# A streaming-encoder step: mLSTM normaliser states turned on TensorE and moved as rows, the sample's x in one DMA

**Trace summary.** The page is one execution under the profiler, slowest core; times in us unless marked ns, Lnnn a source line. Parts: engine busy times, 40 slices in busy tenths (PEclk is TensorE's granted clock), DMA queues, the critical chain, the costliest instruction groups (busy, mean ns, idle before and its releaser), DMA issues.

```text
span 3677.9 us, 26347 instructions
## 1 busy us (share of the span) xinstructions
PE 3095.1 (84%) x9234; PEld 1898.8 (52%) x9234; DVE 2764.1 (75%) x3646; ACT 586.3 (16%) x1534; POOL 1327.7 (36%) x908
## 2 busy tenths in 40 slices
PE   8998697999878189998887644599999999799697
PEld 4447443554456144454347544467666666574243
DVE  1014987767678799878778899878788999777885
ACT  2211210122011031122201344100000000003002
POOL 0001533424336443323335645433323333333771
PEclk9999798999989589999998755699999999999899
DMA  8888999999999999999999999999999999999998
GB/s 272 281 276 327 418 417 418 418 418 419 418 414 404 382 389 417 417 417 386 380 416 405 396 372 381 377 421 421 421 421 421 420 421 420 388 421 415 417 402 359
DMA packets 310516, 1452.99 MB, mean 395 GB/s; under 512 B 26032, under 2 KB 64368, under 8 KB 172272
## 3 DMA queue, kind: packets, MB, share of 16 engines
q0 software_dynamic: 129840, 944.83, 62.9%
q1 hardware_dynamic: 153728, 485.39, 34.3%
q10 hardware_dynamic: 26816, 21.09, 1.7%
HBM read 1424.48 MB, written 26.74 MB: 395 GB/s over the span
## 4 chain that ended last, share of the span: by engine, by line
DMA 42%; DVE 19%; PE 14%; issue 6%; POOL 5%; ACT 1%; SPq 0%; DVEq 0%; ACTq 0%
DMA ring<-in_peer_u,eidx 21%; DMA ring<-in_peer_v,eidx 14%; DVE ring L2316 8%; PE psum L911 6%; DMA W<-in_w_peer_q 5%; POOL ring L843 5%; DVE arena L2328 3%; PE psum L1265 3%; DMA W<-in_w_out 2%; PE psum L1223 1%; PE psum L1174 1%; DVE W L2190 1%; DVE arena L2207 1%; PE psum L1312 1%; DVE arena L2190 1%
## 5 line engine op out<-in xcount | busy, mean ns | idle before, releaser
L2316 DVE CUSTOM_DVE_ANT_0 ring<-ring,cx 128x2048 f32<-128x2048 f32 x576 | 1314.8, 2288 | 294.0 <-DMA ring<-in_peer_u,eidx 291.3
L843 POOL DMA_INDIRECT ring<-in_peer_u,eidx x576 | 847.2, 1471 | 1591.5 <-DVE dots L2316 1173.9
L2328 DVE SCALAR_TENSOR_TENSOR arena<-ring,wts,arena 128x2048 f32<-128x2048 f32 x320 | 752.3, 2351 | 191.8 <-DMA ring<-in_peer_v,eidx 163.2
L911 PE MATMUL psum<-W,actT 128*128 128x512 f32 x1792 | 796.3, 604 | 47.9 <-ACT actT L858 22.6
L843 POOL DMA_INDIRECT ring<-in_peer_v,eidx x320 | 475.4, 1486 | 667.1 <-DVE arena L2328 629.8
L911 PEld LDWEIGHTS psum<-W,actT 128*128 128x128 f32 x1792 | 343.7, 194 | 467.6 <-issue 448.9
L1174 PE MATMUL psum<-actT,W 128*128 128x128 f32 (+2 forms) x1536 | 297.9, 360 | 97.1 <-DMA W<-in_w_peer_q 81.7
L1174 PEld LDWEIGHTS psum<-actT,W 128*128 128x128 f32 x1536 | 272.3, 214 | 121.9 <-DMA W<-in_w_peer_q 93.6
L1783 ACT ACTIVATE gel<-dots 128x8 f32<-128x8 f32 x72 | 15.3, 213 | 1618.4 <-DVE dots L2316 1618.4
L1223 PE MATMUL psum<-arena 128*128 128x512 f32 x512 | 232.4, 613 | 36.7 <-DVE arena L2207 36.7
L911 PE MATMUL psum<-W,arena 128*128 128x512 f32 x512 | 227.4, 605 | 23.9 <-DMA W<-in_w_out 22.6
(11 more groups left out here) (328 smaller groups left out, 2481.2 us busy)
## 6 DMA issues: line engine op xcount, KB each, us to landing
W<-in_w_in SPq DMA_DIRECT2D x168, 1024.0 KB, 12.3
W<-in_peer_v SPq DMA_DIRECT2D x64, 1024.0 KB, 14.5
arena<-in_peer_v SPq DMA_DIRECT2D x64, 1024.0 KB, 16.3
W<-in_w_out SPq DMA_DIRECT2D x48, 1024.0 KB, 16.7
W<-in_w_peer_q SPq DMA_DIRECT2D x48, 1024.0 KB, 27.3
W<-in_w_ple_gate SPq DMA_DIRECT2D x24, 1024.0 KB, 16.1
ring<-in_peer_u,eidx POOLq DMA_INDIRECT x576, 18.2
actT<-a_scratch SPq DMA_DIRECT2D x8, 1024.0 KB, 28.0
```

The source lines that it names most:

```text
L843: pool.indirect_dma_start(ring[:, slot, :], None, a["peer_u" if what == "u" else "peer_v"][0], off(ix, 0)).then_inc(ring_in[slot], 16)
L911: ins = pe.matmul(bank(4 * s + j), lhs(at_k, j), w_pair(q)[:, k, s * CG:(s + 1) * CG], start=(at_k == 0), stop=(at_k == KT - 1))
L2316: dve.tensor_tensor_reduce(row, row, cx[:, :], 1.0, 0.0, ALU.mult, ALU.add, dots[:, n % DEEP, c:c + 1]).then_inc(u_used, 1)
L2328: dve.scalar_tensor_tensor(out=hslot(t), in0=ring[:, slot, :], scalar=wts[:, n % DEEP, c:c + 1], in1=hslot(t), op0=ALU.mult, op1=ALU.add). ...
```

**Timings so far.**

- time, median of 3 runs: 3686.0 us (3678.41 to 3687.3)
- the profiled execution's own time: 3679.74 us
- its span: 3677.9 us
- PE busy: 3095.1 us (84%)
- DVE busy: 2764.1 us (75%)
- ACT busy: 586.3 us (16%)
- POOL busy: 1327.7 us (36%)
- DMA, mean over the span: 395 GB/s
- DMA packets: 310516, of them 26032 under 512 B
- chain that ended last: DMA 42%, DVE 19%, PE 14%, issue 6%, POOL 5%

**Task.**

```python
def _mlstm_chunk(C, n, m, q, k, v, ig, fg):
    ...
    den = jnp.sum(sm, axis=-1) + inter_w * jnp.einsum('bhld,bhd->bhl', q, n)
    h = num / jnp.maximum(jnp.abs(den), jnp.exp(-m_t))[..., None]
    ...
    C_new = carry_decay[..., None, None] * C + jnp.einsum('bhs,bhsd,bhsv->bhdv', ws, k, v)
    n_new = carry_decay[..., None] * n + jnp.einsum('bhs,bhsd->bhd', ws, k)
    return h, C_new, n_new, m_new

def reference(...):
    # prompt: n starts at zero; sample: n starts at state_mlstm_n (1, 1, 4, 128)
    return (y_prompt, y_sample, ret_p, C_p, n_p, m_p, ret_s, C_s, n_s, m_s)
```

**Change tried.** Load of the sample's normaliser: 4 rows into `mrows`, turned by TensorE beside the keys at the start, and copied into `nvs` by ScalarE. Stores: both normalisers are turned by TensorE in `pe_dense` (with the sample's embeddings), copied by ScalarE into `mrows`, and stored as rows. The sample's x: one DMA whose source repeats the 64 rows.

```diff
             else:
-                for c in range(2):
-                    sp.dma_start(dst[c * SAMPLE:(c + 1) * SAMPLE, :], a["x_sample"][0]).then_inc(done, 16)
+                sp.dma_start(dst, a["x_sample"].to_broadcast([2, SAMPLE, D])).then_inc(done, 16)
...
-                pool.dma_start(nvs[:, :], a["state_mlstm_n"][0, 0].rearrange("h k -> k h")).then_inc(small_in, 16)
+                pool.dma_start(mrows[:, 0:MK], a["state_mlstm_n"][0, 0]).then_inc(small_in, 16)
...
                     ins = pe.transpose(bank(6)[:, i * P:(i + 1) * P], krows[:, i * P:(i + 1) * P], ident)
+                pe.wait_ge(small_in, 16 * 3)
+                ins = pe.transpose(bank(6)[:, 2 * P:2 * P + MH], mrows[:, 0:MK], ident[0:MH, 0:MH])
                 ins.then_inc(k_t, 1)
...
                 if t == SB:
                     pe.wait_ge(c0_in, 16)
-                    pe.wait_ge(small_in, 16 * 3)
+                    pe.wait_ge(k_c, 1)
...
                 if m == NVG - 4:
                     pe.wait_ge(p_in, 16 * (NB + 1))
                     for k in range(PK):
-                        ins = pe.transpose(bank(6)[:, k * P:(k + 1) * P], pin[:, SB, k * P:(k + 1) * P], ident)
+                        pe.transpose(bank(6)[:, k * P:(k + 1) * P], pin[:, SB, k * P:(k + 1) * P], ident)
+                    pe.wait_ge(cu, NB)
+                    for x, state in enumerate((nv, nvs)):
+                        ins = pe.transpose(bank(7)[0:MH, x * P:(x + 1) * P], state[:, :], ident)
                     ins.then_inc(p_t, 1)
...
                 act.wait_ge(k_t, 1)
+                act.copy(nvs[:, :], bank(6)[:, 2 * P:2 * P + MH])
                 act.copy(keysT[:, :], bank(6)[:, 0:2 * P]).then_inc(k_c, 1)
...
-                    with nc.allow_non_contiguous_dma(reason="one normaliser column"):
-                        act.dma_start(out["n_" + tag][0, 0].rearrange("h k -> k h"), nvs[:, :] if t == SB else nv[:, :]).then_inc(n_out, 16)
...
             act.wait_ge(p_t, 1)
+            act_o.did(act.copy(mrows[:, 0:2 * P], bank(7)[0:MH, 0:2 * P]))
             act.copy(pT[:, :, SB * P:NB * P], heads(bank(6)[:, 0:PK * P], PK)).then_inc(p_c, 1)
+            act_o.wait()
+            for x, tag in enumerate(("prompt", "sample")):
+                act.dma_start(out["n_" + tag][0, 0], mrows[:, x * P:(x + 1) * P]).then_inc(n_out, 16)
```

More of the change, by code:

```diff
@@ L684, in load_x @@
             else:
-                for c in range(2):
-                    sp.dma_start(dst[c * SAMPLE:(c + 1) * SAMPLE, :], a["x_sample"][0]).then_inc(done, 16)
+                sp.dma_start(dst, a["x_sample"].to_broadcast([2, SAMPLE, D])).then_inc(done, 16)
         def loads_of(j, g, first=0):
-            return 16 * sum((2 if GROUPS[x][j] == SB else 1) for x in range(first, g + 1) if j < len(GROUPS[x]))
+            return 16 * sum(1 for x in range(first, g + 1) if j < len(GROUPS[x]))
         def sp_chain(sp, g):
@@ L2024, in dve_mlstm @@
                     if t == SB:
-                        dve.wait_ge(small_in, 16 * 3)
+                        dve.wait_ge(k_c, 1)
                     o.did(dve.tensor_tensor(state_n[:, :], state_n[:, :], cdbc[:, j, :], ALU.mult))
```

**Effect.** New time over old: 1.0099, so slower.

The changed kernel takes 3719.76 us (median of 4 runs, 3715.14 to 3721.88) against 3682.2 us of the kernel before beside it: a ratio of 1.0099, 95% interval [1.0083, 1.0115]. It is 37.6 us slower; 3,682 us had been forecast, at most 3,692.

A forecast was written before the change was run, and what follows sets the result against it. DMA engines were taken to bound the kernel from about 500 to 3,490 us. Normaliser stores 3.4 plus x 0.5, minus 0.5 for added TensorE and ScalarE work, made 3.4 us less: 3,682 us, range 3,670 to 3,692.

The forecast's parts named there:

- The sample's x moves the same bytes in one transfer: Loads of the sample's x: awaited copies landed in about 17 us, bandwidth and not issue; one issue less gains 0.5 us.
- The landing of about 17 us: Loads of the sample's x in the kernel before: the two awaited copies landed in about 17 us, taken as bandwidth.
- Stores of the normalisers: Around the two stores: 11.2 us transfer time lost, 5.6 us from their 1,024 single-number packets, six tenths counted: 3.4 us gained.
- The load of the normaliser at the start: Kernel start: the load loses its small packets but lands in 7.7 us, before anything needs it; counted as nothing.
- The strongest way to the other side: Freed transfers reorder gathers and weight chunks; matmuls wait for one more chunk, half of 25 us: about 3,698 us.
- The chances: Whole kernel: faster by over 0.3% 0.22, within 0.3% 0.68, slower by over 0.3% 0.10.

**Why the prediction was wrong.**

The change had two parts: the mLSTM normalisers moved as rows of 512 bytes and not number by number, and the sample's x loaded by one DMA whose source is `[2, 64, 2048]` with the 2 a repeat. It was forecast to be 3.4 us faster and is 37.6 us slower.

**Main cause: the single DMA of x runs on two of the 16 DMA engines, since the outermost dimension of its source is 2, and the weights queued behind it wait.** With the x load alone changed, the kernel took 3727.21 us against 3679.73 before, 47.5 us more. With it put back and the normalisers kept as rows it took 3668.89 us. With one DMA of the same bytes, but the 64 rows outermost, it took 3661.39 us; with two DMAs, nothing repeated within one, but an outermost 2, 3722.55 us. (These two take the sample's frames in another order; they are tests, not replacements.) In the changed kernel the DMA share falls to 0.13 at 53 GB/s while the rest of the queue drains, two engines' worth. The second load costs most: the weight chunks issued behind it landed after a median of 66.6 us, against 25.2 before, as they would if a chunk were complete only when its part on the two loaded engines is. TensorE waited 53.9 us for one chunk of `w_out`, against 13.2 before and 12.7 with the normalisers alone. At the first load TensorE waited 46.2 us for x itself, against 8.1 us before, yet other work went on: the store of the prompt's C came at 1705.7 us, against 1693.2 us in the kernel with the normalisers alone, 12.5 us later. The last chunk of `w_out` was issued 55.3 us later than there (1929.1 against 1873.8): 12.5 from the first load and 53.9 - 12.7 = 41.2 from the second make 53.7 of it. At the end the two profiled executions are 44.0 us apart (spans 3719.2 and 3675.2) and the medians 50.9.

Point by point:

- *The sample's x moves the same bytes in one transfer, which is bandwidth and not issue; one issue less is worth 0.5 us.* This step failed: it counted x as a gain of 0.5 us, and the change of x alone cost 47.5 us. The bytes are the same, but 1 MB over two engines at 53 GB/s needs, by estimate, 1,048,576 / 53,000 = 19.8 us with both to itself, and here the gathers and the weights wanted their share of the same two: x, issued at 1248.1 us, let TensorE go on only at 1304.9, 57 us later (before, 19 us: 1249.2 to 1268.3). The landing of about 17 us had been read as if any transfer of these bytes would have all 16 engines; the diff had the answer, a leading dimension of 2.
- *Stores of the normalisers: 11.2 us lost around them, half of it theirs, six tenths of that on the path: 3.4 us.* The mechanism is borne out, the size was too small. With the rows alone the kernel was 10.8 us faster; the two stretches run at 378 and 407 GB/s and not 344 and 367, which gives back 11.2 - 4.6 = 6.6 us, and the last chunk of `w_peer_q` of that group was issued 12.0 us earlier (2017.0 against 2029.0). How much reaches the end the traces don't settle: the spans of the two profiled executions are only 2.7 us apart (3677.9 and 3675.2), the latter being the slowest of that kernel's eight runs.
- *The load of the normaliser at the start loses its small packets, but nothing waits for it: nothing.* Open. The GpSimd queue that carries it has 129,840 packets in either form, so the trace shows none of them gone. With the normalisers alone as rows, the gate weights landed after 16.7 us and not 21.0, the gate matmuls began at 23.3 and not 26.2 us, without the 3.4 us of idle time before them, and the first `w_out` chunk was issued 6.3 us earlier. But with the 64 rows outermost, which has the same start, they landed after 20.4 us, and the lead was not there. By the first x load 2.0 us of the lead were left. So of the 10.8 us of this part the stores' rates account for 6.6 by estimate; the rest is not attributed.
- *The strongest way to the other side: matmuls wait for one more weight chunk, 3,698 us.* A wait for a weight chunk did grow, but that the place agrees is luck: it was said to come from freed transfers meeting in another order and to cost half of 25 us. It came from x, and TensorE's wait there grew by 40.7 us, from 13.2 to 53.9; the 25 us were a chunk's time from issue to landing, not a wait.
- The chances gave slower by over 0.3% a tenth. They rested on the normaliser part, with x counted as half a microsecond gained.

**What to carry to other kernels.**

Read the outermost dimension of a DMA's source before its bytes: with 2 outermost it ran on two engines, and wide transfers behind it on its queue landed late. Merging two DMAs into one by a leading repeat lost 47.5 us here and saved an issue of half a microsecond. The mark of it in a profile is a DMA share near the count of engines over 16, with a rate to match (here 0.13 at 53 GB/s), but only once the other queues have drained: while gathers ran, the share stayed near 1 and the rate alone fell, to about 300 GB/s. The row of landing times of the *next* DMAs on the queue shows the cost.

**What the runs showed of the hardware that had not been expected.**

- Storing 512 single numbers is dear far beyond its 2 KB: the two stores landed after 34 us each, and with rows in their place the stretches around them lost 6.6 us less of transfer time at 417 GB/s. The load of 512 single numbers at the start landed after 7.7 us, and as four rows it landed after 7.7 us as well. The Trainium skill, "DMA: Bandwidth & Descriptors", section "Specifications", puts the smallest transfer for full rate at 512 bytes, with a read-modify-write below it; the rates around the stores agree with the first, the load's landing shows nothing of it, and no run here shows the second.
- Two DMAs of 64 partitions each, over 16 engines, run slower than one over 128: from the x load on, 354 and 358 GB/s over 24 and 27 us, against 416 and 419 with the 64 rows outermost in one DMA. That is 24 x 62/417 + 27 x 61/417 = 3.6 + 3.9 = 7.5 us, and the two kernels differ by 3668.89 - 3661.39 = 7.5 us, an agreement closer than the scatter of the runs warrants. The aim of the change of x was thus sound; but that DMA puts each frame into two neighbouring partitions, so a kernel would have to take the frames in that order. The two ratios' intervals overlap a little ([0.9959, 0.9981] and [0.9923, 0.9966]), and why 64 partitions are slower was not tried by itself. The Trainium skill, "SBUF — State Buffer", section "Door 1: The DMA port swizzle", says that the partitions 0 to 63, or 64 to 127, reach only half of the memory's 16 ports; the lower rate fits that, and no run here isolates it.
